# Issuing one of an expert's three weight refills from ScalarE

## What was changed

The load of a unit becomes a function that takes the engine that issues it. Those refills whose place was last read as the second gate half of an expert are left out of SyncE's list; ScalarE issues each of them in its own instruction stream, right behind its copy of that expert's sums. That is 25 of the 72 refills, the very last unit among them. ScalarE has waited for `unit_used` ahead of the copy in any case, so no wait is added.

```diff
+        def load_from(engine, n):
+            at = home_of(n)
+            if at == HALVES:
+                for h, space in enumerate(slots[at].halves):
+                    engine.dma_start(space, units_in[n][:, h * UNIT // 2:(h + 1) * UNIT // 2]).then_inc(slot_loaded[at], 16)
+            else:
+                engine.dma_start(slots[at], units_in[n]).then_inc(slot_loaded[at], 16)
+
+        SECOND_OF_GATES = [gate_of(e) + 1 for e in range(EXPERTS)]
+
+        def by_scalar(k):
+            return IN_TURN[k - DEEP] in SECOND_OF_GATES
...
             for k in range(DEEP, len(IN_TURN)):
-                sp.wait_ge(unit_used, IN_TURN[k - DEEP] + 1)
-                load(IN_TURN[k])
+                if not by_scalar(k):
+                    sp.wait_ge(unit_used, IN_TURN[k - DEEP] + 1)
+                    load(IN_TURN[k])
...
                 scaled_sums(FIRST_BANK if e == 0 else 0, TR, e)
+                k = IN_TURN.index(gate_of(e) + 1) + DEEP
+                if k < len(IN_TURN) and by_scalar(k):
+                    load_from(act, IN_TURN[k])
```

More of the change, by code:

```diff
@@ L571, in load @@
             def load(n):
[L572 to L577, removed]
+                load_from(sp, n)
             sp.dma_start(X[:, 0, :], x_in[:, 0, :]).then_inc(x_loaded, 16)
```

## The program it belongs to

```
def expert_block(args):
    xb, e = args
    return (jax.nn.silu(xb @ w_gate[e]) * (xb @ w_up[e])) @ w_down[e]
```

## Baseline

| | before |
|---|---|
| time, median of 3 runs | 688.41 us (687.55 to 689.34) |
| the profiled execution: time | 687.79 us |
| the profiled execution: span | 686.0 us |
| TensorE busy | 665.4 us (97%) |
| ScalarE busy | 293.3 us (43%) |
| VectorE busy | 353.8 us (52%) |
| read from HBM | 179.70 MB, mean over the span 263 GB/s |

### One profiled run, no edit

The page is one execution under the profiler, slowest core; times in us unless marked ns, Lnnn a source line. Parts: engine busy times, 40 slices in busy tenths (PEclk is TensorE's granted clock), DMA queues, the critical chain, the costliest instruction groups (busy, mean ns, idle before and its releaser), DMA issues.

```text
span 686.0 us, 12104 instructions
## 1 busy us (share of the span) xinstructions
PE 665.4 (97%) x4941; PEld 538.1 (78%) x4941; DVE 353.8 (52%) x574; ACT 293.3 (43%) x484; POOL 149.3 (22%) x148
## 2 busy tenths in 40 slices
PE   6999999999999999999999999999999999999994
PEld 5998886999999999987999999987555555455552
DVE  6369545666666666676556455584532322232223
ACT  5244556364444444456473534443223222322223
POOL 0597856033333333332004000000000000000000
PEclk9999999999999999999999999999999999999998
DMA  8971324655555554541554346989999999999994
GB/s 341 424 271 61 124 80 171 241 184 184 185 187 186 183 184 183 192 170 62 184 185 132 150 177 271 370 300 425 403 392 423 419 419 420 423 418 420 420 419 195
DMA packets 26257, 181.46 MB, mean 265 GB/s; under 512 B 2912, under 2 KB 3168, under 8 KB 5216
## 3 DMA queue, kind: packets, MB, share of 16 engines
q1 hardware_dynamic: 26064, 180.69, 67.5%
q10 hardware_dynamic: 144, 0.07, 0.1%
HBM read 179.70 MB, written 1.05 MB: 263 GB/s over the span
## 4 chain that ended last, share of the span: by engine, by line
PE 87%; DMA 4%; DVE 3%; POOL 2%; issue 1%; ACT 1%; POOLq 0%; SPq 0%; DVEq 0%; ACTq 0%
PE psum L708 51%; PE psum L1313 8%; PE psum L1337 4%; PE psum L1297 4%; PE psum L1320 4%; DMA small_units<-units_in 4%; PE psum L1329 4%; PE psum L695 1%; PE psum L671 1%; DVE ffn_w_low L549 1%; DVE arena L2278 1%; PE psum L1054 1%; POOL first_odd L1949 1%; DMA const<-const_in 1%; PE psum L747 1%
## 5 line engine op out<-in xcount | busy, mean ns | idle before, releaser
L549 DVE TENSOR_TENSOR ffn_w_low<-ring,ffn_w_high 128x2048 fp32r<-128x2048 f32 x55 | 131.3, 2387 | 111.0 <-ACT ffn_w_high L544 110.7
L544 ACT ACTIVATE ffn_w_high<-ring 128x2048 fp32r<-128x2048 f32 x56 | 107.5, 1919 | 141.1 <-PE psum L708 141.0
L708 PE MATMUL psum<-ht_high,ffn_w_high 128*128 128x256 f32 x552 | 156.8, 284 | 0.8 <-DVE ffn_w_low L549 0.8
L708 PE MATMUL psum<-ht_low,ffn_w_high 128*128 128x256 f32 x552 | 156.2, 283 | 0.0
L708 PE MATMUL psum<-ht_high,ffn_w_low 128*128 128x256 f32 x552 | 156.2, 283 | 0.0
L708 PEld LDWEIGHTS psum<-ht_high,ffn_w_high 128*128 128x128 f32 x552 | 105.9, 192 | 2.5 <-DVE ffn_w_low L549 1.2
L708 PEld LDWEIGHTS psum<-ht_low,ffn_w_high 128*128 128x128 f32 x552 | 105.9, 192 | 0.3
L708 PEld LDWEIGHTS psum<-ht_high,ffn_w_low 128*128 128x128 f32 x552 | 105.9, 192 | 0.0
L2594 DVE SCALAR_TENSOR_TENSOR weighted<-psum,arena,weighted 128x512 fp32r<-128x512 f32 x31 | 23.3, 751 | 66.3 <-ACT weighted L1835 66.3
L1986 POOL TENSOR_TENSOR arena<-arena 128x512 f32<-128x512 f32 x10 | 28.6, 2864 | 119.2 <-ACT arena L1682 96.9
L1813 ACT ACTIVATE arena<-psum,arena 128x512 f32<-128x512 f32 x32 | 22.0, 688 | 57.2 <-PE psum L1313 52.6
(11 more groups left out here) (399 smaller groups left out, 1236.6 us busy)
## 6 DMA issues: line engine op xcount, KB each, us to landing
ring<-units_in SPq DMA_DIRECT2D x93, 1024.0 KB, 4.9
arena<-units_in SPq DMA_DIRECT2D x33, 1024.0 KB, 16.8
spare_units<-units_in SPq DMA_DIRECT2D x10, 1024.0 KB, 16.7
small_units<-units_in SPq DMA_DIRECT2D x9, 1024.0 KB, 16.8
early_unit<-units_in SPq DMA_DIRECT2D x4, 1024.0 KB, 16.1
HN<-units_in SPq DMA_DIRECT2D x4, 1024.0 KB, 16.7
rows<-units_in SPq DMA_DIRECT2D x4, 1024.0 KB, 16.4
features_unit<-units_in SPq DMA_DIRECT2D x4, 1024.0 KB, 19.3
```

The source lines that it names most:

```text
L544: nc.scalar.activation(parts_slot(n)[0], w, ACT.Copy).then_inc(hi_ready, 1)
L549: nc.vector.tensor_tensor(l, ring[:, n % RING, :], h.bitcast(fp32), SUB).then_inc(lo_ready, 1)
L708: last = mm(o, l[a], r[b], start=start and (a, b) == pairs[0], stop=stop and (a, b) == pairs[-1])
```

## Timing with the edit

Run time went up by 1.1%.

| | before | after |
|---|---|---|
| time, median | 687.98 us (687.21 to 689.34, 4 runs) | 695.15 us (694.42 to 696.08, 4 runs) |
| ratio after to before | | 1.0107, 95% interval 1.0094 to 1.0119 |
| the profiled execution: time, span | 687.79, 686.0 us | 695.70, 693.8 us |
| SyncE's queue (q1), ScalarE's queue (q10) | 180.69 MB, 0.07 MB | 154.48 MB, 26.28 MB |

The account below looks back on a forecast made before the run. It took the expert stage's transfers, at 420 GB/s, as the limit. Waits of 3.7 to 6.2 us by 632 us, less about 2.1 at the end, net 1.6 to 4.1; it took +2.4, so 690.8 us, range 687.0 to 694.8.

Parts of the forecast that it names:

- the waits at the end: TensorE's waits of 0.79 and 1.11 us for units at the expert stage's end; about 2.1 us forecast to go.
- The transfers run at their limit, the change can only reorder.: Expert stage: 421 and 420 GB/s with DMA engines fully busy; bytes unchanged, so the load is reordered, not lowered.
- What it costs on the engines is little.: ScalarE's issues: 0.33 us each into a queue with room, less than the slack of its copies.
- ScalarE's units land early, SyncE's, needed sooner, later.: Expert stage: the last unit, issued by ScalarE at 632 instead of 649.93 us, lands early; SyncE's sooner-needed units land later.
- TensorE must wait 3.7 to 6.2 us by 632 us.: Expert stage: 16.5 undelivered units are SyncE's, only 15 unread, so TensorE waits for about 1.5 to 2.5 units.
- From 632 us on SyncE's units arrive faster than they are used: Expert stage after 632 us: SyncE's units outpace their use, so the end waits, about 2.1 us, go.
- +2.4 us: Whole kernel: forecast net slowdown, taken from 1.6 to 4.1 us because a slow landing on ScalarE's queue lessens it.
- The other side: Expert stage rival: queues share, SyncE's units come just in time, only the end waits go, 686.3 us; no separate chance.

## Review

### Why the prediction had the mechanism right and the size wrong

Predicted were 690.8 us, measured 695.15.

The main cause: ScalarE's last nine refills overtake units in SyncE's queue that TensorE needs sooner. With only those nine issued by ScalarE the kernel took 695.08 us, with only the first sixteen of the 25 it took 687.81 us, against 695.15 for the change and 687.98 before. The unit that sets the end is down of expert 25. SyncE issued it at 613.38 us and it landed at 651.3, while the kernel before read it at 641.67; that is 9.6 us late, of which about 2 come back because the waits at the end fall away: the spans of the two profiled executions are 7.8 us apart.

- **"The transfers run at their limit, the change can only reorder."** Right. They moved 420 GB/s before and after. The Trainium skill, "DMA: Bandwidth & Descriptors", section "Issuing engines are not separate DMA queues", says that transfers interleave on the same 16 engines whoever issued them, and that issuing from several engines saves issue time alone; the trace agrees, 420 GB/s with one queue and with two.
- **"What it costs on the engines is little."** Right. An issue on ScalarE took 0.33 to 0.45 us, and with the first 16 of them alone the time was that of the kernel before (ratio 0.9999, 0.9990 to 1.0009).
- **"ScalarE's units land early, SyncE's, needed sooner, later."** Right: in the median 10 us from issue to landing on ScalarE's queue, 34 to 36 on SyncE's, where in the kernel before all had taken 28. The Trainium skill, "DMA: Bandwidth & Descriptors", section "Queues, rings and completion order", says that each DMA engine goes round-robin between the queues that have work, a packet at a time. The trace agrees: from 636 to 640 us, with a unit of ScalarE's under way, its queue moved 107 packets and SyncE's 110, and the sum of both stayed at 420 GB/s.
- **"TensorE must wait 3.7 to 6.2 us by 632 us."** About right: it waited 0.48 and 3.91 us, at 618 and 623 us.
- **"From 632 us on SyncE's units arrive faster than they are used", so that no later wait counts.** This is the step that failed; the waits at the end did go. The prediction counted units at one instant, 632 us, and took an average rate behind it: 15 of SyncE's units unread for 43.7 us, one in 2.9 us, where the transfers bring one in 2.49. But the reads are not even. Five of those 15 are read from 632 to 641.67 us in the kernel before, one in 1.9 us, and so the lateness grows for another 10 us. The same count at 641.67, where the kernel before read down of expert 25, goes so. Some (675.66 - 641.67)/2.49 = 13.7 units were outstanding, and ten of SyncE's were needed later than this one. So 3.7 units had still to land up to it: 3.7 x 2.49 = 9.1 us, near the 9.6 measured. One of them was ScalarE's last, since TensorE, now late itself, freed its place only at 640.95 us; issued at 632 it would have taken its 2.49 us of the transfers a little sooner, and the sum would be the same. Less the 2.1 us of the waits at the end (1.11, 0.79 and 0.20 us) this is 7.0 us, where 7.2 was measured. The prediction's +2.4 us had the wait at 632 us for the term that decides, and then took its lower half because ScalarE's queue might land slowly.
- **The lateness of the units one by one** (landing in the changed kernel less reading in the kernel before) shows the same: down of expert 21 4.8 us, 22 5.7, 24 6.6, 25 9.6, 26 7.7, 29 5.9, 30 2.7. The 9.6 us are the largest of all units.
- **What the prediction left out, and what it cost:** TensorE's clock fell to 0.50 (1.2 GHz) after the wait of 3.91 us, and the delay grew to 8.7 us by expert 23. It looks like the missing 4.8 us and is not. With four idle matmuls in that wait the clock stayed at 1.00, and the kernel took 694.87 us instead of 695.15: TensorE came sooner to the units at 644 and 651 us and waited 1.18 and 1.11 us for them. That the slow stretch stayed free has some luck in it: in the changed kernel TensorE came to the unit that landed at 651.29 us 0.77 us ahead of it.
- **The other side, that the two queues share so that SyncE's units still come in time, 686.3 us:** did not occur; down of expert 25 came 9.6 us late. That the overtaking is what counts, and not the second queue, is shown by the run with the same 25 issues, 13 of them four experts later: 691.19 us, 4.0 us less. The 3.2 us that stay fit the overtaking that is left, since those units still land in 10 us: the latest of SyncE's units then is down of expert 29, 4.4 us after its reading in the kernel before.

A reordering in SyncE's queue alone, with nine refills about 11 places earlier, took 693.57 us, 6.0 us more than the kernel before in the same round (687.56); about 3.3 us of that can be laid to a queue that ran dry meanwhile, so it supports the theory without proving it.

### What to carry to other kernels

When transfers are the limit, a queue's order is a schedule: a second queue does not add bandwidth, it lets its transfers overtake, and what it overtakes must be needed later. To price it, walk through all overtaken units and compare when each lands with when it is needed; the largest difference counts, not the one at a convenient instant. A stall or a slow clock ahead of a late landing costs nothing as long as the landing still comes later (here by 0.77 us), so look first at what the chain of waits goes through.

### What the runs showed of the hardware

- An issue is cheap in a queue with room and long behind many loads. In the expert stage of the kernel before SyncE's took 0.33 or 0.43 us with up to nine of its loads of 1 MB not yet landed (once 0.96), and mostly 2.1 us, at most 6.3, with ten to twelve; in the kernel with two queues one took 9.8 us. ScalarE's, with at most two of its own loads not yet landed, took at most 0.45 us.
- TensorE's clock was granted at 0.50 right behind an idle gap of 3.91 us, and at 1.00 when four matmuls filled the gap, yet the kernel gained only 0.3 us by it (694.87 and 695.15 us), within the spread of the runs.
- A load of 1 MB in one piece on ScalarE's short queue took 8.6 to 10.9 us from issue to landing in the expert stage, some four times the 2.49 us that it takes of the engines' time. While its packets moved, from 636 to 640 us, the two queues moved nearly the same number, and two of SyncE's units landed 4.98 us apart, at 635.90 and 640.88 us, where they land 2.49 us apart alone. The count (packets, MB, share of the 16 engines):

```profile
q10 hardware_dynamic: 107, 0.88, 52.6%
q1 hardware_dynamic: 110, 0.80, 48.3%
```
